# A fused trunk kernel: the order of weight remainders on VectorE in the DeltaNet head loop

**Trace summary.** The page is one execution under the profiler, slowest core; times in us unless marked ns, Lnnn a source line. Parts: engine busy times, 40 slices in busy tenths (PEclk is TensorE's granted clock), DMA queues, the critical chain, the costliest instruction groups (busy, mean ns, idle before and its releaser), DMA issues.

```text
span 3207.2 us, 68702 instructions
## 1 busy us (share of the span) xinstructions
PE 3066.7 (96%) x22230; PEld 2661.8 (83%) x22230; DVE 2213.7 (69%) x4240; ACT 1702.7 (53%) x3775; POOL 863.3 (27%) x1485
## 2 busy tenths in 40 slices
PE   5999999999989999999999999999999999999998
PEld 4888888888878888888888887888888888888887
DVE  5767676767655688767887767885677655776566
ACT  5565656565544555444555556764555544555444
POOL 1000000000010388888888820670000000000000
PEclk8999999999989999999999999999999999999999
DMA  6444444444457777877778776795766777666764
GB/s 166 123 126 121 124 121 124 123 122 127 116 163 191 190 206 204 219 212 197 200 206 215 198 200 169 216 264 141 189 187 183 196 183 183 182 184 184 185 160 140
DMA packets 1036180, 556.46 MB, mean 174 GB/s; under 512 B 38192, under 2 KB 1023952, under 8 KB 1035584
## 3 DMA queue, kind: packets, MB, share of 16 engines
q1 hardware_dynamic: 969088, 491.18, 57.6%
q10 hardware_dynamic: 58160, 37.63, 4.0%
q0 software_dynamic: 8848, 26.59, 2.6%
HBM read 528.30 MB, written 27.03 MB: 173 GB/s over the span
## 4 chain that ended last, share of the span: by engine, by line
PE 71%; DVE 12%; ACT 7%; issue 7%; DMA 1%; ACTq 1%; DVEq 1%; POOL 0%; SPq 0%; POOLq 0%
PE bank L308 41%; PE bank L309 21%; DVE w_lo L292 4%; ACT w_hi L286 2%; PE bank L639 1%; DVE y L1805 1%; ACT T L959 1%; PE bank L305 1%; ACT L959 1%; DVE tiles L1982 1%; DVE normed L1994 1%; DVE tiles L334 1%; PE bank L306 1%; ACT dec L959 1%; PE bank L816 1%
## 5 line engine op out<-in xcount | busy, mean ns | idle before, releaser
L292 DVE TENSOR_TENSOR w_lo<-raw,w_hi 128x512 fp32r<-128x512 f32 x1856 | 1294.0, 750 | 103.0 <-ACT w_hi L286 99.3
L308 PE MATMUL bank<-act,w_hi 128*128 128x512 f32 x3376 | 1236.6, 408 | 48.2 <-DVE w_lo L292 37.7
L309 PE MATMUL bank<-act,w_lo 128*128 128x256 f32 x4352 | 1227.1, 282 | 0.0
L308 PE MATMUL bank<-mid,w_hi 128*128 128x512 f32 x3072 | 1092.4, 400 | 5.0 <-DVE w_lo L292 4.1
L286 ACT ACTIVATE w_hi<-raw 128x512 fp32r<-128x512 f32 x1856 | 1037.2, 619 | 67.4 <-PE bank L309 43.8
L309 PE MATMUL bank<-mid,w_lo 128*128 128x256 f32 x3072 | 862.3, 281 | 0.0
L309 PEld LDWEIGHTS bank<-act,w_lo 128*128 128x128 f32 x4352 | 830.6, 191 | 0.8
L308 PEld LDWEIGHTS bank<-act,w_hi 128*128 128x128 f32 x3376 | 641.0, 190 | 209.7 <-DVE w_lo L292 41.9
L308 PEld LDWEIGHTS bank<-mid,w_hi 128*128 128x128 f32 x3072 | 580.0, 189 | 150.5 <-DVE w_lo L292 5.6
L309 PEld LDWEIGHTS bank<-mid,w_lo 128*128 128x128 f32 x3072 | 582.5, 190 | 0.2 <-issue 0.2
L324 ACT ACTIVATE tiles<-bank 128x256 f32<-128x256 f32 x323 | 123.3, 382 | 539.0 <-PE bank L309 534.9
(11 more groups left out here) (342 smaller groups left out, 2990.2 us busy)
## 6 DMA issues: line engine op xcount, KB each, us to landing
raw<-in_mlp_w_up_dram SPq DMA_DIRECT2D x128, 1024.0 KB, 6.5
raw<-in_mlp_w_down_dram SPq DMA_DIRECT2D x128, 1024.0 KB, 6.2
raw<-in_gdn_w_in_dram SPq DMA_DIRECT2D x96, 1024.0 KB, 5.9
raw<-in_gdn_w_out_dram SPq DMA_DIRECT2D x32, 1024.0 KB, 6.2
raw<-in_ple_w_gate_dram SPq DMA_DIRECT2D x32, 1024.0 KB, 6.2
raw<-in_s_w_out_dram SPq DMA_DIRECT2D x28, 1024.0 KB, 6.8
raw<-in_s_w_in_dram ACTq DMA_DIRECT2D x10, 1024.0 KB, 6.9
c_scratch<-c_pow ACTq DMA_DIRECT2D x32, 256.0 KB, 4.5
```

The lines of the kernel that those rows point to most:

```text
L292: eng.tensor_tensor(w_lo[par][:, c], raw[slot][:, c], w_hi[par][:, c].bitcast(F32), ALU.subtract).then_inc(S("lo_ready"), 1)
L308: eng.matmul(a[:, :], w_hi[par][:, w], rhs[:, k0 + kt, :], start=(k0 + kt == 0), stop=False)
L309: mm = eng.matmul(a[:, 0:NT], w_lo[par][:, w], rhs[:, k0 + kt, 0:NT], start=False, stop=(k0 + kt == kend - 1))
```

**Starting point.**

| | before |
|---|---|
| median of three runs | 3208.01 us |
| the profiled execution, its time / span | 3208.9 / 3207.2 us |
| PE busy, share of the span | 3066.7 us, 96% |
| VectorE (DVE) busy | 2213.7 us, 69% |
| ScalarE (ACT) busy | 1702.7 us, 53% |
| `w_hi` of one quarter, ACT L286, mean | 619 ns |
| `w_lo` of one quarter, DVE L292, mean | 750 ns |
| load of one `gdn_w_in` chunk, 1 MB, issue to landing | 5.9 us |

**Task.**

```python
for i in range(2):                       # layer 0: gated DeltaNet, layer 1: S5
    hn = rms_norm(h, norm_mix[i])
    h = h + (gdn_mixer(hn, ...) if i == 0 else s5_mixer(hn, ...))
    h = h + square(relu(rms_norm(h, norm_mlp[i]) @ w_up[i])) @ w_down[i]
    h = h + sigmoid(rms_norm(h, norm_ple[i]) @ w_gate[i]) * (p[i] @ w_proj[i])
return rms_norm(h, norm_final)

def gdn_mixer(hn, ...):                  # 256 positions, 16 key heads, 32 value heads
    q, k, v, z, b, a = split(hn @ w_in)
    q, k, v = silu(causal_conv(q, k, v)) # 4 taps
    q, k = l2_normalize(q), l2_normalize(k)
    # per chunk of 64: M = strict(K K^T * beta * decay); T = inverse(I + M)
    # outputs and the state by T, K, V, decay; then rms_norm(o) * silu(z), @ w_out
```

**Change tried.** On VectorE, `low(20)` and `low(21)` go from the end of the head to just ahead of `unit_qk(r + 1)`; `low(8)` goes from between the two products of `qkT` to ahead of both; and `low(9)` takes its place, where it stood behind the first convolution of the head after. On ScalarE, step 17 rounds the quarters 17 to 21 in a row, where it rounded 17 to 19, and steps 20 and 21 round nothing. The work and its sizes stay the same.

```diff
@@ ScalarE, head(r, last)
-                    ahead = {0: (0,), 1: (2,), 2: (3,), 3: (), 17: (17, 18, 19), 18: (), 19: ()}
+                    ahead = {0: (0,), 1: (2,), 2: (3,), 3: (), 17: (17, 18, 19, 20, 21), 18: (), 19: (), 20: (), 21: ()}
@@ VectorE, head(r, last)
                 gate(n + 3, 1, y[:, 3, :])
+                if not last:
+                    low(8)
                 w("qk_done")
...
                 TT(bh(qkT), bh(dec), qk, ALU.mult).then_inc(S("qk_decay"), 1)
                 if not last:
-                    low(8)
+                    low(9)
                 w("qk_decay")
...
                     conv(r + 1, n + 5, 0)
-                    low(9)
                     low(10)
...
                     low(18)
                     low(19)
+                    low(20)
+                    low(21)
                     unit_qk(r + 1)
...
-                if not last:
-                    low(20)
-                    low(21)
```

**Forecast.** TensorE was taken to bound the head loop but for two waits per head; 1.93 - 1.04 + 0.27 = 1.16 us per head, times 15 heads 17.4 us, takes 3208.0 to 3190.6 us, within 3183 to 3199 us.

**Outcome.** The kernel now needs 1.2% less time.

| | before | after |
|---|---|---|
| median, number of runs | 3208.03 us, 4 | 3170.43 us, 4 |
| lowest to highest | 3201.92 to 3215.75 us | 3158.39 to 3180.07 us |
| profiled execution, time / span | 3208.9 / 3207.2 us | 3158.39 / 3156.7 us |
| PE busy | 3066.7 us | 3035.3 us |
| DVE / ACT busy | 2213.7 / 1702.7 us | 2211.7 / 1704.1 us |

The ratio of after to before is 0.9882, with a 95% interval of 0.9858 to 0.9907: faster by 37.6 us, where 17.4 us was forecast. The two spans stand 50.5 us apart, since the profiled execution of after is the fastest of its four. 32.4 us of that lie ahead of the last remainder of `mid` (913.9 us before, 881.5 us after), which is the head loop. The other 18.1 us lie behind it, where the change does nothing.

A forecast was written before the change was run, and what follows sets the result against it.

The forecast's parts named there:

- The direction: Whole kernel: the change makes it faster, chance 0.90; no change 0.07, slower 0.03.
- the wait that goes at step 0: Head loop, step 0: TensorE's wait for remainders 20 and 21 goes entirely, a gain of 1.93 us per head.
- its price on ScalarE: Head's end: two more roundings, 0.52 us each, ahead of the logarithms make unit keys and key products 1.04 us later.
- the new wait in the middle: Steps 13 to 14: most of the 1.31 us wait returns as a wait for the state; gain 0.27 us per head.
- that the change acts on waits alone: Head loop only: TensorE is the limit but for two waits per head, 1.93 us at step 0, 1.31 us at 13.
- The way to a slower time: Head's end: roundings 20 and 21 wait for their chunk, 2 us per head, about 3221 us; chance of slower 0.03.

**Why the prediction was wrong.**

Forecast was 3190.6 us, with 3183 to 3199 us as the range; measured was 3170.4 us. The direction, the wait that goes at step 0 and its price on ScalarE were right. The sum left out one term, sized another too small, and had the new wait in the middle at the wrong place. The products late in the kernel added a difference that comes and goes between executions.

**The main cause of the gain is the hole at step 0.** A hole is here a stretch in which TensorE waits. At step 0, the first quarter of each head, it waited 1.93 us for a remainder that VectorE made last; with the change this wait is gone. With only the tail of the change (remainders 20 and 21 ahead of the unit keys, with their roundings) the kernel took 3181.6 us against 3208.6 us: 27.0 of the 37.6 us. With only the middle (remainders 8 and 9 earlier) it took 3201.7 us, 7.0 us less.

**The step that failed: that the change acts on waits alone.** The prediction priced each wait by its idle time and had no term for TensorE's clock, which the page before gives as 1.00, from one window of 52 us. That window held a head without a fall; the heads on either side read 0.97. Before, TensorE's clock fell to 1.2 GHz for some 3.4 us right behind step 0's wait in every second head from the fourth on, seven times in all, at 1.4 us each: about 10 us. After, it doesn't fall once in the head loop of the profiled execution. That the hole makes it fall is shown by putting it back: with all of the change in place and a wait of 2.1 us at step 0 the clock fell in twelve heads between 90 and 860 us and the kernel took 3226.8 us; with a wait of 1.5 us at the same place it fell in none, and the kernel took 3201.0 us. With the longer wait VectorE also makes one remainder last again, but for TensorE only the wait differs: a head without a fall takes 53.1 us in place of 52.5 us. The length of the head alone doesn't do it: without a fall a head took 52.5 us with the 1.5 us hole, and the clock fell in kernels with shorter heads (51.85 and 52.2 us) and with longer ones (53.1 and 53.2 us).

**The wait at step 0 was sized too small.** It was entered at 1.93 us, the idle time that the profile lists. From the unit keys to ScalarE's first copy behind step 0 it took 8.38 us before and 6.20 us after, so the hole cost 2.18 us. TensorE's rows of before have the difference. The last matmul ahead of the wait starts at 395.68 us, and in a stream the next would start 0.12 us later, at 395.80; it starts at 397.89, 2.09 us late. Listed idle time begins only at the modelled end, 0.16 us later than that. Then the first matmul pair takes 0.45 us (397.89 to 398.34) where the next takes 0.35. That makes 2.19 us. The wait of 1.5 us that was put in cost 1.82 us by the same reading.

**The price on ScalarE was right.** Two roundings more ahead of the logarithms were to delay the unit keys by 1.04 us and the key products with them. From ScalarE's copy of the state to the next unit keys it took 14.11 us before and 15.15 us after, which is 1.04 us, and the wait of the key products went from 0.2 to 1.3 us a head. With only the roundings moved the kernel took 3232.9 us, 24.3 us more than before: 15.6 us for the roundings, and the rest for falls of the clock, twelve in place of six. The way to a slower time that the prediction named, these roundings waiting for their chunk to land, didn't come: ScalarE's five ran in one row of 2.70 us without idle time.

**The middle was near in size, but its wait went elsewhere.** Most of the 1.31 us that TensorE waited at step 13 was to come back at step 14, as a wait for the state behind the second convolution, and 0.27 us was to stay as gain. Only 0.2 us came back there. The larger part, 0.8 us, came back at step 13 itself: TensorE waits for ScalarE's copy of VN (415.07 us), which stands behind the tanh of the first convolution, and this tanh waits for VectorE (idle until 414.22 us). 0.36 us of gain stayed with the middle alone, 0.41 us with all of the change.

**The sum, put right, for the head loop.** 14 heads at 1.55 us (2.18 - 1.04 + 0.41) are 21.7 us; the last head saves the hole once more, 2.2 us; the first pays 0.8 us, since its 51.7 us (76.1 to 127.8 us) became 52.5 us; seven falls are 10 us. Together 33 us, against 32.4 us read from the two traces at the end of the loop (913.9 and 881.5 us), and against 17.4 us forecast. 3208 less 33 us is 3175 us; the four runs lie at 3158, 3164, 3177 and 3180 us. The lowest had faster late products, by its profile: from about 2400 us on 290 of L309's matmuls per 100 us in place of 284, at a granted clock of 1.00 in both, which is 13.6 us. That the 3164 us run, which has no trace here, had them too is argued and not shown. By the two upper ones the change is worth 28 to 31 us.

**Left open.** Making the hole 2.1 us in place of 1.5 us brought the falls; how often they come is another matter. With the same 1.93 us at step 0 the clock fell in every third head when only the middle was changed, in every second one before, and in nearly every one with only the roundings moved. Other idle time in the head grew in that order (1.5, 1.8, 2.9 us by the lists of waits), and so did the length of a head (51.85, 52.21, 53.23 us without a fall); which of the two counts wasn't told apart. Once begun, the falls of a trace come at equal distances (157.0, 105.8 and 54.6 us in the same order), so where in time a hole lies may count as much as its size; no run tests that. These counts are of one execution each.

**What to carry to other kernels.**

A wait of the engine that bounds the kernel costs more than its listed idle time: here 0.25 to 0.3 us each time, and behind holes of 1.9 and 2.1 us often a fall of TensorE's clock that cost 1.4 us. So read the granted clock of several rounds of a loop, not of one, and look at finer windows wherever a mean is not 1.00. Filling one hole of about 2 us was worth more than the list of waits said, and a hole needn't go entirely: at 1.5 us in place of 2.1 us the clock already stayed up here. Work that moves into an engine's idle time is free only there: price what it delays on the engine that feeds it.

**What the runs showed of the hardware.**

A hole of 1.5 us per head at one place left the granted clock at 1.00 through 15 heads; one of 2.1 us at the same place made it fall to 0.50 for some 3.4 us in twelve heads between 90 and 860 us. The fall mostly starts when TensorE is already busy again. With holes of 2.1 us it came from 0.5 to 1.5 us into the work behind the hole, a little later from one head to the next; then one head had none, and in the one after it the clock fell 0.2 us before the hole ended (at 842.65 us, with the first matmul at 842.86 us).

Dense products without any wait, at a granted clock of 1.00, ran at one of two paces: 284 or 289 to 290 of L309's matmuls per 100 us. Three of the seven profiled executions (one for each kernel) had the faster pace from about 2400 us on, each the fastest of its kernel: with the whole change, with its middle alone, and with the larger hole. The other four (before, the tail alone, ScalarE's part alone, the smaller hole) had the slower one. The smaller hole holds the whole change and was slow, so the change doesn't set the pace by itself. All three fast ones had the middle of the change, and no trace here shows the kernel before at the faster pace; of its 32 executions two took 3188.5 and 3189.6 us, some 19 us under the median, but they have no trace. So it looks like a property of the execution, which isn't shown; what sets it, no view here shows.
